# One product for two experts' blocks made into two, five unread products on TensorE, and one wait of the extra block moved

### What does this kernel compute?

```python
hn = _rmsnorm(x, norm_ffn[layer], RMS_EPS)
p_grp = softmax(hn @ w_group + b_group)              # top 1 of 4 groups
e_in = (hn @ w_expert + b_expert)[chosen group]      # 8 experts in it
top_v, top_i = top_k(e_in, 2)
wts = softmax(top_v) * g_w
# every expert e: the tokens that chose it
y_e = (silu(x_e @ w_gate[e]) * (x_e @ w_up[e])) @ w_down[e]
x = x + sum over a token's two experts of wts * y_e
```

### What does the change do?

The product that made the blocks of experts 0 and 1 together becomes one function, called once for each. Expert 0's call stands where the product stood. Expert 1's stands after expert 0's gate and up products and ahead of the product that spreads the slots, which gets another PSUM bank and loses one wait. DVE makes the 0/1 matrix in two halves, ScalarE copies the blocks out in two calls. TensorE gets five products into a bank that nobody reads while DVE runs the router. The loads of an extra block's gate and up weights lose the wait for the down product of expert 30, which now stands ahead of its down weights alone.

```diff
@@ -998,6 +998,17 @@
             for n in range(NC):
                 out_chunk(1, n)
 
+            def first_blocks(l, e):
+
+                cut = x_sb.rearrange("p i (q c) -> p i c q", c=NC)
+                pe.wait_ge(s_dpc, 2 * l + e + 1)
+                for c in range(NC):
+                    at_ = P * (c % 2) + TB * e
+                    for i in range(NT):
+                        ins = pe.matmul(first_bank(c)[:, at_:at_ + TB], cut[:, i, c, :], first_rows[:, i, TB * e:TB * e + TB], start=(i == 0), stop=(i == NT - 1))
+                    ins.then_inc(s_dp, 1)
+                pe.nop().then_inc(s_xt, 1)
+
             def norm_router(l):
                 n = 1 + 2 * l
                 cut = x_sb.rearrange("p i (q c) -> p i c q", c=NC)
@@ -1036,6 +1047,8 @@
                     o_ = bank(5)[:, 256 + 36 * i:256 + 36 * i + 36]
                     ins = pe.matmul(o_, lgT[:, P * i:P * i + P], K("two_of_36"), start=True, stop=True)
                 ins.then_inc(s_lg, 1)
+                for c in range(5):
+                    pe.matmul(bank(0), K("ones"), hnT[:, c, :], start=True, stop=True)
                 pe.wait_ge(s_oh, l + 1)
                 ones_, earlier_ = count16[:, 0:P], count16[:, P:2 * P]
                 for i in range(NT):
@@ -1047,12 +1060,7 @@
                     ins = pe.matmul(bank(4)[:, 128:160], ones_, hot16[:, i, :], start=(i == 0), stop=(i == 3))
                 ins.then_inc(s_rk, 1)
 
-                pe.wait_ge(s_dpc, l + 1)
-                for c in range(NC):
-                    for i in range(NT):
-                        ins = pe.matmul(first_bank(c)[:, P * (c % 2):P * (c % 2) + P], cut[:, i, c, :], first_rows[:, i, :], start=(i == 0), stop=(i == NT - 1))
-                    ins.then_inc(s_dp, 1)
-                pe.nop().then_inc(s_xt, 2)
+                first_blocks(l, 0)
 
             def block_transposes(par):
                 cut = rows[par].rearrange("p (q c) -> p c q", c=NC)
@@ -1151,6 +1159,7 @@
                     if behind == 2:
                         combine(e - 2, par, (0, 1))
                     if behind == 0:
+                        first_blocks(l, 1)
                         slots_spread()
                     elif not last:
                         transposed(e + 1, 1 - par, n + 1 if par == 1 else n)
@@ -1163,9 +1172,8 @@
                 def slots_spread():
 
                     pe.wait_ge(s_dg, l + 1)
-                    pe.wait_ge(s_xr, B + 2)
                     for half in range(2):
-                        ins = pe.matmul(bank67[:, half, :], K("ones"), slot_diag[:, 512 * half:512 * half + 512], start=True, stop=True)
+                        ins = pe.matmul(bank_pair[2][:, half, :], K("ones"), slot_diag[:, 512 * half:512 * half + 512], start=True, stop=True)
                     ins.then_inc(s_sb, 1)
                     pe.wait_ge(s_slot, 4 * l + 4)
 
@@ -1632,8 +1640,9 @@
                 dve.wait_ge(s_rk, l + 1)
                 own.next(dve.scalar_tensor_tensor(out=key, in0=bank(4)[:, 0:128].rearrange("p (i e) -> p i e", i=NT)[:, :, 0:2], scalar=1.0, in1=hot16[:, :, 0:2], op0=ALU.add, op1=ALU.mult))
                 two = first_rows.rearrange("p i (k s) -> p i k s", k=2)
-                own.next(dve.tensor_tensor(two, K("one_to_64").unsqueeze(1).unsqueeze(1).to_broadcast([P, NT, 2, TB]), key.unsqueeze(3).to_broadcast([P, NT, 2, TB]), ALU.is_equal))
-                dve.tensor_tensor(first_rows, first_rows, over(cols["rstd"], P), ALU.mult).then_inc(s_dpc, 1)
+                for e in range(2):
+                    own.next(dve.tensor_tensor(two[:, :, e, :], K("one_to_64").unsqueeze(1).to_broadcast([P, NT, TB]), key[:, :, e:e + 1].to_broadcast([P, NT, TB]), ALU.is_equal))
+                    dve.tensor_tensor(two[:, :, e, :], two[:, :, e, :], over(cols["rstd"], TB), ALU.mult).then_inc(s_dpc, 1)
                 own.mark(dve.tensor_copy(rank, bank(4)[:, 0:128].rearrange("p (i e) -> p i e", i=NT)))
                 own.next(dve.tensor_copy(cnt, bank(4)[:, 128:160]))
                 own.next(dve.tensor_tensor(edges, cnt.unsqueeze(2).to_broadcast([P, EXPERTS, MORE]), K("block_edges").unsqueeze(1).to_broadcast([P, EXPERTS, MORE]), ALU.is_gt))
@@ -2149,23 +2158,23 @@
                         act.wait_ge(s_cm, 4 * (B + e - 1))
                     expert_rounded(par).then_inc(s_er, 1)
 
-                def first_copies():
-
-                    for par in range(2):
-                        for c in range(NC):
-                            act.wait_ge(s_dp, NC * l + c // 2 * 2 + 2)
-                            at_ = P * (c % 2) + TB * par
-                            ins = act.activation(xT[par][:, c, :], first_bank(c)[:, at_:at_ + TB], ACT.Copy, scale=cols[f"g_ffn{l}"][:, c:c + 1])
-                        ins.then_inc(s_xr, 1)
+                def first_copies(e):
+
+                    for c in range(NC):
+                        act.wait_ge(s_dp, NC * (2 * l + e) + c // 2 * 2 + 2)
+                        at_ = P * (c % 2) + TB * e
+                        ins = act.activation(xT[e][:, c, :], first_bank(c)[:, at_:at_ + TB], ACT.Copy, scale=cols[f"g_ffn{l}"][:, c:c + 1])
+                    ins.then_inc(s_xr, 1)
 
                 def first_step():
 
                     tanh(0, 0)
+                    first_copies(1)
                     act.wait_ge(s_disp, 16 * 2 * NT * (l + 1))
                     load_rows(2)
                     hround(0, 0)
                     act.wait_ge(s_sb, l + 1)
-                    act.activation(slot_row, bank67.rearrange("p a b -> p (a b)"), ACT.Copy).then_inc(s_sfb, 1)
+                    act.activation(slot_row, bank_pair[2].rearrange("p a b -> p (a b)"), ACT.Copy).then_inc(s_sfb, 1)
 
                 def step(e, par, last=False, rows_left=True):
 
@@ -2177,7 +2186,7 @@
                     eround(e - 1, 1 - par)
                     hround(e, par)
 
-                first_copies()
+                first_copies(0)
                 first_step()
                 step(1, 1)
                 step(2, 0)
@@ -2367,7 +2376,6 @@
                 pool.wait_ge(s_slot, 4 * l + 4)
                 pool.wait_ge(s_xt, EXPERTS * (l + 1) - 1)
                 pool.wait_ge(s_up, EXPERTS * (l + 1) - 1)
-                pool.wait_ge(s_down, EXPERTS * (l + 1) - 1)
                 v = s_ov[l]
                 n = pool.value_load(extra_tab[0:1, 0:1], min_val=0, max_val=EXTRA)
                 with pool.If(n > 0):
@@ -2376,6 +2384,7 @@
                         e = pool.value_load(extra_tab[0:1, bass.ds(b + 1, 1)], min_val=0, max_val=EXPERTS - 1)
                         pool.dma_start(slot_w(3), a["moe_w_gate"][l, bass.ds(e, 1)].rearrange("o (p c) n -> (o p) c n", c=NC)).then_inc(v["w"], 16)
                         pool.dma_start(slot_w(4), a["moe_w_up"][l, bass.ds(e, 1)].rearrange("o (p c) n -> (o p) c n", c=NC)).then_inc(v["w"], 16)
+                        pool.wait_ge(s_down, EXPERTS * (l + 1) - 1)
                         pool.dma_start(slot_w(5, 4), a["moe_w_down"][l, bass.ds(e, 1)].rearrange("o (p c) n -> (o p) c n", c=4)).then_inc(v["w_down"], 16)
                         wait_extra(pool, l, "combined", b, NT - 1)
 
```

### What did one profiled run look like?

How to read it: one execution, slowest core, us unless ns; L and a number is a source line. 1 busy time by engine, 2 the same in 40 slices (tenths; PEclk the granted TensorE clock), 3 DMA queues, 4 the chain that set the end, 5 groups by cost and what they waited for, 6 DMA issues and landing times.

```text
span 1769.8 us, 28828 instructions
## 1 busy us (share of the span) xinstructions
PE 1591.8 (90%) x10878; PEld 898.9 (51%) x10878; DVE 885.0 (50%) x1240; ACT 486.3 (27%) x1316; POOL 168.2 (10%) x186
## 2 busy tenths in 40 slices
PE   6998878979999999999969998897999999999995
PEld 5666777665444333333347774576444434333332
DVE  3364443542555555555553536636255555555564
ACT  4643102232222221122133225533222222221111
POOL 3463221211000000000010000101000000000000
PEclk9998889989999999999979999898999999999997
DMA  8712000359999999999922231015999999999993
GB/s 262 277 51 65 4 4 3 112 202 371 421 421 421 421 422 421 421 422 421 418 73 95 76 115 47 1 48 219 389 421 421 421 421 422 421 421 422 421 381 147
DMA packets 93882, 484.21 MB, mean 274 GB/s; under 512 B 19661, under 2 KB 21197, under 8 KB 43022
## 3 DMA queue, kind: packets, MB, share of 16 engines
q1 hardware_dynamic: 81934, 452.12, 62.9%
q10 hardware_dynamic: 9056, 16.06, 2.4%
q0 software_dynamic: 2816, 14.94, 2.1%
HBM read 460.29 MB, written 22.81 MB: 273 GB/s over the span
## 4 chain that ended last, share of the span: by engine, by line
PE 51%; DMA 34%; DVE 7%; issue 2%; SPq 2%; ACT 2%; POOL 1%; DVEq 0%; POOLq 0%; ACTq 0%; PEldq 0%
DMA second_slot<-in_moe_w_up 33%; PE bank_pair L769 16%; PE bank_pair L1069 12%; PE bank_pair L1083 4%; PE bank_pair L751 4%; PE bank_pair L1091 3%; PE bank_pair L1053 2%; SPq L698 1%; DVE stat L1821 1%; PE bank_pair L1289 1%; PE bank_pair L1062 1%; PE bank_pair L1278 1%; DVE x_sb L1692 1%; PE bank_pair L1309 1%; DVE scratch L1453 1%
## 5 line engine op out<-in xcount | busy, mean ns | idle before, releaser
L1692 DVE SCALAR_TENSOR_TENSOR x_sb<-bank_pair,scratch,x_sb 128x1024 f32<-128x1024 f32 x260 | 321.5, 1278 | 5.3 <-PE bank_pair L1091 2.9
L1069 PE MATMUL bank_pair<-first_slot,scratch 128*64 128x512 f32 x512 | 231.3, 597 | 35.8 <-DMA second_slot<-in_moe_w_up 35.7
L1070 PE MATMUL bank_pair<-shared_scratch,scratch 128*64 128x512 f32 x528 | 239.6, 601 | 0.0
L1069 PE MATMUL bank_pair<-shared_scratch,scratch 128*64 128x512 f32 x496 | 225.4, 601 | 14.0 <-DMA shared_scratch<-in_moe_w_up 10.7
L1070 PE MATMUL bank_pair<-second_slot,scratch 128*64 128x512 f32 x512 | 231.3, 597 | 0.0
L1677 DVE SCALAR_TENSOR_TENSOR small_scratch<-small_scratch,bank_pair 64x512 f32<-64x512 f32 x65 | 44.2, 681 | 365.7 <-ACT small_scratch L2103 365.7
L1091 PE MATMUL bank_pair<-scratch_r 64*128 64x512 f32 x1040 | 188.2, 423 | 9.1 <-DVE x_sb L1692 7.7
L2103 ACT ACTIVATE small_scratch<-bank_pair 64x512 f32<-64x512 f32 x65 | 38.5, 592 | 543.9 <-PE bank_pair L1070 543.9
L1069 PEld LDWEIGHTS bank_pair<-first_slot,scratch 128*64 128x64 f32 x512 | 65.7, 136 | 181.5 <-issue 126.2
L1091 PEld LDWEIGHTS bank_pair<-scratch_r 64*128 64x128 f32 x1040 | 115.8, 191 | 78.6 <-issue 51.8
L1069 PEld LDWEIGHTS bank_pair<-shared_scratch,scratch 128*64 128x64 f32 x496 | 64.1, 137 | 155.4 <-issue 126.5
(11 more groups left out here) (329 smaller groups left out, 2358.6 us busy)
## 6 DMA issues: line engine op xcount, KB each, us to landing
shared_scratch<-in_moe_w_up SPq DMA_DIRECT2D x64, 1024.0 KB, 26.0
shared_scratch<-in_moe_w_down SPq DMA_DIRECT2D x64, 1024.0 KB, 26.0
third_slot<-in_moe_w_down SPq DMA_DIRECT2D x64, 1024.0 KB, 25.9
first_slot<-in_moe_w_gate SPq DMA_DIRECT2D x64, 1024.0 KB, 24.0
second_slot<-in_moe_w_up SPq DMA_DIRECT2D x64, 1024.0 KB, 26.2
shared_scratch<-in_moe_w_gate SPq DMA_DIRECT2D x60, 1024.0 KB, 24.0
scratch<-expert_rows ACTq DMA_DIRECT2D x30, 512.0 KB, 7.9
first_slot<-in_a_w_in SPq DMA_DIRECT2D x16, 512.0 KB, 9.1
```

The costliest lines, as they stand in the source:

```text
L1069: pe.matmul(o_[0:TB, :], xT[par][:, c, :], gate_w[:, c, :], start=(c == 0), stop=(c == NC - 1))
L1070: ins = pe.matmul(o_[TB:2 * TB, :], xT[par][:, c, :], up_w[:, c, :], start=(c == 0), stop=(c == NC - 1))
L1692: return dve.scalar_tensor_tensor(out=x_sb[:, i, :], in0=bank_pair[2 + i % 2].rearrange("p a b -> p (a b)"), scalar=expert_wts[:, i, bass. ...
```

### How long did it take before?

| what | value |
|---|---|
| median of three runs | 1773.51 us |
| profiled execution | 1771.41 us, span 1769.8 us |
| TensorE busy | 1591.8 us, 90% |
| DVE, ScalarE busy | 885.0 us (50%), 486.3 us (27%) |
| DMA, mean over the span | 273 GB/s |
| DMA in the two expert loops, from the page's slices | 418 to 422 GB/s, share 9 tenths or more |
| chain that ended last | TensorE 51%, DMA 34%, DVE 7% |

### What did the forecast say?

The prediction took the expert loops to be bound by the weight stream, with the DMA engines full at 420 GB/s. It summed 1773.5 + 27 (split) + 4 (extra block's early loads) = 1804.5 us, range 1789 to 1811.

### Did it help?

New time over old: 1.0244, so slower.

The kernel after takes 1816.14 us (median of four runs, 1809.4 to 1821.3) against 1773.2 before (four runs). The ratio is 1.0244, with a 95% interval of 1.0191 to 1.0296: 43 us slower (34 to 52).

A forecast was written before the change was run, and what follows sets the result against it.

The forecast's parts named there:

- Loading the weights is the limit, not the columns: Product making the blocks of experts 0 and 1: loading strided x_sb weights limits it, so each new product loads all again, 15.5 us.
- Expert 0's block comes about 0.5 us sooner: Start of each layer's experts: shorter DVE operations before the product bring expert 0's block only about 0.5 us sooner.
- The stream stalls 13.5 us in each layer: Weight stream before expert 1's products: 15.5 - 0.5 - 1.5 = 13.5 us of stall per layer, 27 us in all.
- The clock behind the product: TensorE around the blocks' product: the higher clock held is worth nothing to a product limited by loads.
- The five unread products on TensorE: During DVE's router work: the five idle products fill DVE time and hold a higher clock, worth nothing to the load-limited product.
- The extra block's early loads cost 4 us, 0 to 8: End of layer 1: sharing the full stream delays expert 31's loads by 0 to 8 us, estimated at 4.
- The way to "not slower": Blocks' product: columns set the cadence, two products of 8.6 us, stream never empties, 1772 us; faster 0.05, same 0.05.

### Why the prediction missed its range

The forecast was slower, to 1804.5 us (1789 to 1811); the kernel took 1816.14. The direction, the main mechanism and the pace of the product were right. Two terms were too small: 4 us for the extra block's early loads, where 14.2 were measured, and 27 us for the split, where 31.5 were measured, because a lower clock in the products behind it was put at nothing.

- **Main cause.** The split of the product that makes the blocks of experts 0 and 1 costs 31.5 us by itself, of the change's 43. A second product of 15.5 us in each layer stands ahead of expert 1's products, whose first half releases expert 3's loads, and the weight stream runs empty meanwhile (DMA engines 7% busy from 414 to 420 us). With the second product cut to a quarter (4.06 us) the kernel with the split alone was only 6.6 us above the one before.
- **"Loading the weights is the limit, not the columns."** Right. Half the columns took 15.50 us against 15.55, and with 128 columns in each of the two products they took 15.55 and 15.50. With contiguous weights the product fell to 7.36 us at full clock, so the stride of 8 elements (32 bytes) is what makes this load slow. The Trainium skill, "Advanced Engine Details and Errata", section "SBUF Cachelines", has SBUF in lines of 16 bytes, with a penalty where each access goes to another line. By that rule a stride of 32 bytes pays each time, and the run with contiguous weights agrees: 0.115 us a record against 0.24.
- **"Expert 0's block comes about 0.5 us sooner."** Right: from the start of DVE's count matrix to the product it took 2.12 us (378.68 to 380.80) and not 2.67 (388.04 to 390.71). Expert 2's first load gains nothing by it, as that waits for the scatter.
- **"The stream stalls 13.5 us in each layer", with 1.5 us of slack.** Right in kind, too small: 31.5 us over two layers are 15.7 each. The issue of expert 3's load came 17.2 us later after DVE's count matrix than before, in layer 0: 15.5 for the second product, 0.6 less for the sooner start, 1.4 for expert 0's gate and up products (8.41 us against 7.02) and 0.9 between the second product and the issue (7.49 against 6.60). Less the 1.5 us of slack that is 15.7. The 1.4 and the 0.9 are what the sum lacked.
- **The clock behind the product was put at nothing, and this step failed.** The prediction said that a higher clock is worth nothing to a product limited by loads. That is true of the product and not of what follows it. With 64 columns the clock stayed at 0.50 through the first product, where with 128 it rose to 1.00, and expert 0's products started at 0.85 us a record against 0.43. In the second product it fell from 1.00 to 0.50 again. With 128 columns in both products, the same work otherwise, the loads of experts 2 and 3 were 2.98 and 3.36 us closer in the two layers, and the split cost 26.4 us, close to the 27 of the forecast. The two ratios' intervals overlap, so the size of this term rests on the trace.
- **The five unread products on TensorE hold no clock.** The prediction took it that they hold a higher one. They ended 2.7 us ahead of the next products, those that count the tokens, and the clock fell to 0.50 ahead of the blocks' product anyway; alone they changed nothing (ratio 1.0010, 0.9984 to 1.0037).
- **"The extra block's early loads cost 4 us, 0 to 8."** Mis-sized, and the largest miss: with their wait moved alone the kernel took 14.2 us more. The forecast assumed that sharing the stream could delay expert 31 by 8 us at most. When GpSimd issued the first of these loads (1693.23), expert 31's up load had some 8.4 us to go by the time that it took before, and two equal shares of the stream, by an estimate from that, would not have delayed it by more. The delay was as long as the whole 4 MB take (10.0 us at 420 GB/s): expert 31's up weights landed 35.82 us after their issue, against 25.55. TensorE's clock was 0.50 after 10.7 us of idling, which took 2.9 us more. The Trainium skill, "DMA: Bandwidth & Descriptors", section "Queues, rings and completion order", lets each DMA engine take turns, packet by packet, between the queues that have work. The trace agrees: the up load of the extra block, issued last, landed at 1714.4, 2.5 us behind that of expert 31, issued 17.7 us before it. Why the share was more than half is open. In the stretch from 1650 to 1730 us the profile counts 13.1 KB a packet on GpSimd's queue (6.37 MB in 485) and 7.3 on SyncE's (24.68 MB in 3398), so turns by packet would favour GpSimd's; that is an estimate, and no run tries it.
- **Why the early weights bring nothing.** In the kernel with the moved wait alone they had landed 27 us before their first use (1714.4, 1741.14). Before the change they had landed at 1719.60 + 12.6 = 1732.2, and the extra block's products started at 1734.35, behind ScalarE's copies of the block (the wait that ended last, 1.9 us). So in these traces the removed wait had held up nothing.
- **The way to "not slower", 0.135 us a record with fewer columns,** was read from a product with contiguous weights at full clock. Strided ones took 0.24.

Put together: 1773.2 + 31.5 + 14.2 = 1818.9, 2.8 us above the median measured. With the medians subtracted (33.5 and 15.4) it is 1822.1; both lie within the interval of the whole change.

### What carries over to other kernels?

Halving the moving columns of a product saved nothing here, where weight loads are busy throughout and the records keep their pace at either clock; splitting it doubled it. Ask of a split which wait its second half now stands in front of: here the products that free the buffers of a full weight stream. A load moved ahead into a full stream can delay the transfer that is wanted next by its whole size (here 4 MB, 10.3 us), so first look which wait ends last where the moved data are used.

### What was not expected of the hardware?

- The strided float32 weight load took the same time at both clocks: 33 records in 7.75 us at 0.50, and 33 in 7.76 us at 1.00 in the product with 128 columns. With contiguous weights 33 took 6.94 us at 0.50 and 35 took 3.66 us at 1.00. Transposes of the same x_sb with the same stride ran at 1.15 / 8 = 0.14 us each before the change, with one record for an instruction and not two, so the stride does not slow every use of it as much; why was not tried.
- Through 15.5 us of the product with 64 columns TensorE showed no idle time, and the clock stayed at 0.50; with 128 columns at the same pace it rose to 1.00 within the first half. The low clock costs the next products: 0.85 us a record for the first three, then 0.43. Why the columns matter to the clock, no run shows.
